# Two blocks of a network on one core: order of the S5 mixer's products, and two norms from one pass over x

**Profile.** One profiled execution on the slowest core, in us unless ns is written; L12 is line 12 of the kernel. 1 busy time (PEld: TensorE's weight loads), 2 busy tenths in 40 slices (PEclk: granted clock), 3 DMA queues, 4 the chain that ended last, 5 costly groups with the idle time before them and its releaser, 6 DMA issues. The chain is left out here.

```text
span 3144.6 us, 37640 instructions
## 1 busy us (share of the span) xinstructions
PE 2979.7 (95%) x15080; PEld 2479.0 (79%) x15080; DVE 1809.5 (58%) x2514; ACT 1100.3 (35%) x1569; POOL 402.6 (13%) x385
## 2 busy tenths in 40 slices
PE   5999998999998999999899899999899999999999
PEld 4777776788876878888767778888898887778887
DVE  7355436866675568778534665555774536654444
ACT  3222224323332333223323432333554435542322
POOL 0000001486760100000001000000000102100000
PEclk9999998999998999999898899999999999999999
DMA  6343222455555545555322444345553422023232
GB/s 260 128 139 101 101 94 88 129 162 186 188 199 187 189 165 177 173 169 173 100 74 76 145 136 133 130 138 162 167 182 121 132 94 72 25 88 101 94 98 83
DMA packets 123822, 421.00 MB, mean 134 GB/s; under 512 B 21520, under 2 KB 21520, under 8 KB 122880
## 3 DMA queue, kind: packets, MB, share of 16 engines
q1 hardware_dynamic: 102096, 369.67, 36.8%
q0 software_dynamic: 10480, 39.85, 3.8%
q10 hardware_dynamic: 11072, 9.07, 0.9%
HBM read 401.31 MB, written 19.86 MB: 134 GB/s over the span
## 5 line engine op out<-in xcount | busy, mean ns | idle before, releaser
L121 DVE TENSOR_TENSOR wl<-raw,wh 128x1024 fp32r<-128x1024 f32 x506 | 654.6, 1294 | 582.7 <-ACT wh L118 547.0
L112 PE MATMUL bk<-HH,wh 128*128 128x512 f32 x2176 | 863.8, 397 | 24.8 <-DVE HL L133 14.3
L112 PE MATMUL bk<-HL,wh 128*128 128x512 f32 x2176 | 857.1, 394 | 0.0
L112 PE MATMUL bk<-HH,wl 128*128 128x512 f32 x2176 | 855.6, 393 | 0.0
L118 ACT ACTIVATE wh<-raw 128x1024 fp32r<-128x1024 f32 x506 | 530.9, 1050 | 433.4 <-PE bk L112 420.9
L112 PEld LDWEIGHTS bk<-HH,wh 128*128 128x128 f32 x2176 | 414.8, 191 | 118.5 <-DVE HL L133 16.7
L112 PEld LDWEIGHTS bk<-HH,wl 128*128 128x128 f32 x2176 | 414.5, 191 | 87.7
L112 PEld LDWEIGHTS bk<-HL,wh 128*128 128x128 f32 x2176 | 415.0, 191 | 85.5 <-issue 0.7
L124 DVE CUSTOM_DVE_ANT_0 ttr<-ar,cB 128x1024 f32<-128x1024 f32 x240 | 315.7, 1316 | 2.2
L112 PE MATMUL bk<-gh,wh 128*128 128x512 f32 x704 | 274.5, 390 | 1.1 <-DVE gl L121 1.1
L112 PE MATMUL bk<-gh,wl 128*128 128x512 f32 x704 | 274.1, 389 | 0.0
(11 more groups left out here) (292 smaller groups left out, 3931.2 us busy)
## 6 DMA issues: line engine op xcount, KB each, us to landing
raw<-in_wts_dram SPq DMA_DIRECT2D x506, 512.0 KB, 3.6
ar<-in_ada_dram SPq DMA_DIRECT2D x176, 512.0 KB, 4.2
first<-in_ada_dram SPq DMA_DIRECT2D x16, 512.0 KB, 15.3
F_d<-CA POOLq DMA_DIRECT2D x8, 512.0 KB, 5.4
E_d<-stg POOLq DMA_DIRECT2D x16, 256.0 KB, 5.0
M_d<-K_d POOLq DMA_DIRECT2D x8, 512.0 KB, 10.6
EB<-E_d POOLq DMA_DIRECT2D x8, 512.0 KB, 4.6
EB<-M_d POOLq DMA_DIRECT2D x8, 512.0 KB, 5.2
```

The source lines that it names most:

```text
L112: return Nothing() if self.e is None else self.e.matmul(*a, **k)
L121: return Nothing() if self.e is None else self.e.tensor_tensor(*a, **k)
```

**Starting point.**

- time, median of 3 runs: 3140.8 us (3137.95 to 3156.52)
- profiled execution: its time, its span: 3146.43 us, 3144.6 us
- granted TensorE clock, mean: 0.962
- TensorE busy (matmul): 2979.7 us, 95%
- VectorE busy: 1809.5 us, 58%
- ScalarE busy: 1100.3 us, 35%
- GpSimd busy: 402.6 us, 13%
- multiply-and-reduce for the modulation, VectorE: 240 x 1316 ns, 315.7 us
- matmul waits for `Ux`: 14.3 us in three waits, the longest 6.2

**Task.**

```python
# S5 mixer, 64 groups of 16 channels, 64 states each
u = h @ w_in
s[t] = a * s[t-1] + B @ u[t]          # per group, complex
y = Re(C @ s) + d * u
out = ya * sigmoid(yb)                # ya, yb = gelu(y) @ w_glu

# at the change of blocks
x = x + g2 * conv_ffn(h, ...)         # end of the first block (f1)
x = rms_norm(x) * final_norm_g        # final norm ("fin")
h = rms_norm(x) * norm1_g * (1 + sc1) + sh1    # first norm of the second block ("e")

# modulation, for each of 4 layers: 6 x 1024 numbers
mod = silu(c) @ ada_w[layer] + ada_b[layer]
```

**Modification.**

- S5 on TensorE: projections 0 to 3, `past` and `own` of quarter 0, then all of projections 4 to 7, then `past` and `own` of quarter 1, `out(0)` and the rest as before. VectorE's splits are reordered to match.
- The four fetches of `Ux` move from ScalarE's DMA queue to GpSimd's, between the table loads.
- Final norm and first norm: for each tile ScalarE squares both x and x times the final gain. With r1 the final norm's factor and m the mean square of x times gain, the second norm's factor is 1/sqrt(m r1² + eps). x times (gain x modulation) is scaled by the product of both factors for `h`; x itself is scaled by the final norm's factor during the projections of the even mixer.
- In every norm with sums on GpSimd, tile 6 goes to TensorE's sums rather than to GpSimd's addition.
- `KNOTS` has other values.

```diff
-KNOTS = ((0, 0), (2, 16), (12, 24), (60, 48), (75, 48), (128, 82), (152, 90), (220, 144), (240, 150), (320, 180), (332, 192), (600, 192))
+KNOTS = ((0, 0), (2, 16), (12, 24), (58, 48), (76, 48), (122, 78), (138, 78), (152, 88), (212, 124), (222, 124), (240, 136), (260, 136), (318, 192), (600, 192))
...
 def norm_sum(e, n, b):
-    e.wait_ge(*pool.of(("ss", n.tag, 6)))
+    e.wait_ge(*pool.of(("ss", n.tag, 5)))
     token_sums(e, b, n.ssq[:, :n.t], w, True, False)
-    e.wait_ge(*act.of(("sq", n.tag, 7)))
-    token_sums(e, b, n.tm[1][:, :n.t], w, False, True).then_inc(*pe.up(("ms", n.tag)))
+    for j in (6, 7):
+        e.wait_ge(*act.of(("sq", n.tag, j)))
+        mm = token_sums(e, b, n.tm[j % 2][:, :n.t], w, False, j == 7)
+    mm.then_inc(*pe.up(("ms", n.tag)))
...
 # s5_pe
     past(0)
     own(0)
-    for _ in range(2):
-        next(g)
+    run(g)
     past(1)
     own(1)
-    run(g)
     out(0)
...
 # s5_act
-    for m in range(4):
+    for m in range(8):
         u(m)
-    fetch(0)
-    u(4)
-    u(5)
-    fetch(1)
-    u(6)
-    u(7)
-    fetch(2)
-    fetch(3)
...
 # s5_vec
     lo(e, base["s5u"] + 5 + 3)
+    lo(e, base["s5u"] + 7 + 3)
     scan(1)
-    lo(e, base["s5u"] + 7 + 3)
     scan(2)
...
 # s5_pool
     for n, (kind, bt) in enumerate(LOADS):
         sl = n % 5
+        for qr in {5: (0, 1), 9: (2,), 10: (3,)}.get(n, ()):
+            fetch(qr)
...
-n_e = norm("e", X, L, HH, HL, 2, (0, 1), [], direct=True, b=4)
+n_e = norm("e", X, L, HH, HL, 2, (0, 1), [], b=4)
...
+def twin_square(e, j):
+    norm_square(e, n_fin, j, vec, ("x", ("f1", "dn", len(BLOCKS) - 1), j))
+    if j > 2:
+        e.wait_ge(*pool.of(("sg", j - 2)))
+    e.activation(sqg[:, :] if j == 0 else pr[j % 2][:, :], X[:, j, :], ACT.Square, scale=vec_of("fng", j)).then_inc(*act.up(("sg", j)))
...
+def twin_pe(e):
+    claim(e, 5)
+    w = con("one1024")[:, 0:1]
+    e.wait_ge(*pool.of(("ss", "fin", 5)))
+    token_sums(e, 5, ssq[:, :], w, True, False)
+    e.wait_ge(*pool.of(("sg", 5)))
+    token_sums(e, 5, sqg[:, :], w, False, False, 4)
+    for j in (6, 7):
+        e.wait_ge(*act.of(("sq", "fin", j)))
+        token_sums(e, 5, tm[j % 2][:, :], w, False, False)
+        e.wait_ge(*act.of(("sg", j)))
+        mm = token_sums(e, 5, pr[j % 2][:, :], w, False, j == 7, 4)
+    mm.then_inc(*pe.up(("ms", "fin")))
+    claim(e, 4)
+    e.wait_ge(*vec.of("both"))
+    spread(e, 4, both, 4).then_inc(*pe.up(("turned", "e")))
+    bank[4] = (vec, ("xs", "e", 7))
+    spread(e, 5, n_fin.st, 4).then_inc(*pe.up(("turned", "fin")))
+    bank[5] = (vec, ("x", "fin", 7))
...
+def twin_vec(e):
...
+    norm_inverse(e, n_fin)
+    e.wait_ge(*vec.now())
+    e.tensor_tensor(n_e.st, BK[5][:, 4:8], n_fin.st, ALU.mult).then_inc(*vec.up())
+    e.wait_ge(*vec.now())
+    e.tensor_tensor(n_e.st, n_e.st, n_fin.st, ALU.mult).then_inc(*vec.up("again"))
+    norm_inverse(e, n_e)
+    e.wait_ge(*vec.now())
+    e.tensor_tensor(both, n_e.st, n_fin.st, ALU.mult).then_inc(*vec.up("both"))
...
+def fin_scale(e, j):
+    e.wait_ge(*pe.of(("turned", "fin")))
+    e.scalar_tensor_tensor(out=X[:, j, :], in0=X[:, j, :], scalar=vec_of("fng", j), in1=BK[5][:, :],
+                           op0=ALU.mult, op1=ALU.mult).then_inc(*vec.up(("x", "fin", j)))
...
-    fin_vec(e)
-    norm_vec(e, n_e)
-    even_vec(e, v_x, beside=lambda e, m: [norm_step_vec(e, n_ce, i) for i in CONTEXT.get(m, ())])
+    twin_vec(e)
+    even_vec(e, v_x, fin_scale, beside=lambda e, m: [norm_step_vec(e, n_ce, i) for i in CONTEXT.get(m, ())])
```

More of the change, by code:

```diff
@@ L430, in norm, with token_sums @@
             return n
-        def token_sums(e, b, src, w, start, stop):
+        def token_sums(e, b, src, w, start, stop, c0=0):
             for tt in range(src.shape[1] // 128):
-                mm = e.matmul(BK[b][:, tt:tt + 1], src[:, tt * 128:tt * 128 + 128], w, start=(start and tt == 0),
+                mm = e.matmul(BK[b][:, c0 + tt:c0 + tt + 1], src[:, tt * 128:tt * 128 + 128], w, start=(start and tt == 0),
                               stop=(stop and tt == src.shape[1] // 128 - 1))
@@ L962, in ret_pool @@
                     e.tensor_tensor(ssq[:, :], ssq[:, :], pr[j % 2][:, :], ALU.add).then_inc(*pool.up(("vsum", h, j)))
-            for j in range(1, 7):
+            for j in range(1, 6):
                 norm_add(e, n_f0, j)
@@ L1015, in ffn_act @@
                     hi(e, last_unit((f.tag, "dn", bi), m, n) + 2)
-                    if f.nxt is not None and bi == len(f.blocks) - 1:
+                    if f.nxt is n_fin and bi == len(f.blocks) - 1:
+                        twin_square(e, m)
+                    elif f.nxt is not None and bi == len(f.blocks) - 1:
                         norm_square(e, f.nxt, m, vec, ("x", (f.tag, "dn", bi), m))
@@ L1403, in u @@
                 e.dma_start(U_d[m].rearrange("(s x) (g c) -> (x g) s c", s=8, c=64), s.uS[m % 4][:, :].rearrange("p (s c) -> p s c", s=8)).then_inc(*d_u[m].up(("u", m)))
[L1405 to L1412, removed]
             def y(qr):
@@ L1525, in s5_pool, with fetch @@
             fence(e, "ffn0")
+            def fetch(qr):
+                for m in (2 * qr, 2 * qr + 1):
+                    e.wait_ge(*d_u[m].of(("u", m)))
+                e.dma_start(s.Ux[:, 16 * qr:16 * qr + 16, :].rearrange("p (m g) c -> p m (g c)", m=2),
+                            U_d[2 * qr:2 * qr + 2].rearrange("m p x -> p m x")).then_inc(*d_ux[qr].up(("ux", qr)))
             for n, (kind, bt) in enumerate(LOADS):
                 sl = n % 5
+                for qr in {5: (0, 1), 9: (2,), 10: (3,)}.get(n, ()):
+                    fetch(qr)
                 if n >= 5:
@@ L1549, in build @@
         n_fin = norm("fin", X, L, None, None, None, None, [])
-        n_e = norm("e", X, L, HH, HL, 2, (0, 1), [], direct=True, b=4)
-        def fin_vec(e):
-            norm_inverse(e, n_fin)
-            for j in range(8):
-                e.wait_ge(*pe.of(("turned", "fin")))
-                e.scalar_tensor_tensor(out=X[:, j, :], in0=X[:, j, :], scalar=vec_of("fng", j), in1=BK[n_fin.b][:, :], op0=ALU.mult, op1=ALU.mult).then_inc(*vec.up(("x", "fin", j)))
+        n_e = norm("e", X, L, HH, HL, 2, (0, 1), [], b=4)
@@ new lines, in build, with twin_add @@
+        both = nst[:, 96:100]
+        gains = nst[:, 104:112]
+        sqg = rs
+        def twin_square(e, j):
[3 more added lines that the diff above has]
+            e.activation(sqg[:, :] if j == 0 else pr[j % 2][:, :], X[:, j, :], ACT.Square, scale=vec_of("fng", j)).then_inc(*act.up(("sg", j)))
+        def twin_add(e):
+            for j in range(1, 6):
+                norm_add(e, n_fin, j)
+                e.wait_ge(*act.of(("sg", j)))
+                e.tensor_tensor(sqg[:, :], sqg[:, :], pr[j % 2][:, :], ALU.add).then_inc(*pool.up(("sg", j)))
@@ new lines, in twin_act, with scaled @@
+        def twin_act(e):
+            norm_root(e, n_fin, 5)
+            e.wait_ge(*vec.of("again"))
+            e.activation(n_e.st, n_e.st, ACT.Sqrt, bias=con("eps"), scale=1.0).then_inc(*act.up(("root", "e")))
+            for j in range(8):
+                norm_high(e, n_e, j)
+        def twin_vec(e):
+            need_mod(e, 2, 0)
+            need_mod(e, 2, 1)
+            e.tensor_tensor(gains, mods[:, 2, 8:16], vec_of("fng", 0, 8), ALU.mult).then_inc(*vec.up("gains"))
+            norm_inverse(e, n_fin)
+            e.wait_ge(*vec.now())
[5 more added lines that the diff above has]
+            e.tensor_tensor(both, n_e.st, n_fin.st, ALU.mult).then_inc(*vec.up("both"))
+            def scaled(j):
+                e.wait_ge(*pe.of(("turned", "e")))
+                if j >= 2:
+                    e.wait_ge(*act.of(("hh", "e", j - 2)))
+                    e.wait_ge(*vec.of(("h", "e", j - 2)))
+                e.scalar_tensor_tensor(out=tm[j % 2][:, :], in0=X[:, j, :], scalar=gains[:, j:j + 1], in1=BK[4][:, :],
+                                       op0=ALU.mult, op1=ALU.mult).then_inc(*vec.up(("xs", "e", j)))
+            scaled(0)
+            for j in range(8):
+                if j < 7:
+                    scaled(j + 1)
+                norm_low(e, n_e, j)
@@ L2135, in tensor_program @@
             ffn_pe(e, f1)
[L2136 to L2139, removed]
+            twin_pe(e)
             def context(e, m):
@@ L2182, in scalar_program @@
             ffn_act(e, f1)
[L2183 to L2186, removed]
+            twin_act(e)
             def context(e, m):
@@ L2238, in gpsimd_program @@
             e.dma_start(dc[:, :], d["dftc"]).then_inc(*d_ev.up("even"))
-            for j in range(1, 7):
-                norm_add(e, n_fin, j)
+            twin_add(e)
             end(pool, "f1")
```

**Forecast.** TensorE, busy for 95% of the span, was taken to bound the kernel. Gains of 11.5 us at the change of blocks, 13.5 in S5 and 3 at other norms summed to 28, from 3141 to 3113 us, range 3099 to 3131.

**After the run.** New time over old: 0.9845, so faster.

The kernel after takes 3098.01 us (median of 4 runs, 3094.08 to 3102.55) against 3146.98 us for the kernel before in the same comparison (4 runs, 3137.95 to 3156.52): a ratio of 0.9845, 95% interval 0.9824 to 0.9866, or some 49 us less. The profiled executions have spans of 3092.3 and 3144.6 us, 52.3 us apart. The forecast was 28 us, from 3141 to 3113.

A forecast was written before the change was run, and what follows sets the result against it.

The forecast's parts named there:

- S5: In the S5 mixer, TensorE waits 14.3 us for carried inputs; earlier fetches and projections in between were to win 13.5 us.
- A change within 1%: The whole kernel's time staying within 1% of before: chance 0.54, against 0.42 for faster by over 1%.
- the two places: Where TensorE stands idle: between the final norm and the next norm (11.5 us), and at carried-input waits (13.5 us).
- the spread of the modulation products: Moving modulation products among weight units was taken as neutral, with no gain or loss in the sum.
- the other norms: Norms elsewhere drop one GpSimd addition and order sums better: about 0.7 us at some five exposed ones, 3 us.
- Idle time was taken for all that can be won: Across the kernel, TensorE is busy 95% of the span, so time can only be won where it stands idle.
- the change of blocks: From the final norm's reciprocal to the next norm's first scaling: about 15 us saved, 3.4 returned, net about 11.5.
- Removing a pass over x: Between the final norm's reciprocal and the next norm's first scaling, 18.4 us apart, about 15 us would go.
- The sums over tokens: Two more sets now end the path between the two norms; at 1.71 us each they return 3.4 us.
- the store ahead of the first fetch: Before the first carried-input fetch, its last store lands about 4.5 us after issue, so GpSimd could fetch at about 960.
- The loss that was feared: Table loads delaying carries on GpSimd's queue and products making VectorE late in the third feed-forward: about 3155 us, chance 0.04.

**Why the forecast of 3113 us was too high.**

The kernel came to 3098.01 us, 49 us below the kernel before as timed beside it (3146.98; 3140.8 when the forecast was made), where 28 were forecast. A change within 1% had been held more likely than the gain of 1.5% that came. The direction and the two places were right; the main cause of the gap is one term that was taken as zero, the spread of the modulation products over the weight units, worth 13 us by itself. By stage, the two profiled executions are 24 us further apart than forecast: 11 in the stages that the spread changed, 6.5 at the two places that were priced, 7.5 in the retention stage by a scatter of the clock, which is luck, and 2 elsewhere, less the 3 forecast for the other norms.

**The spread of the modulation products was taken as neutral.** That is the step that failed. The forecast gave no reason for it. The same products move from one stage to another, and they turned out not to be free wherever VectorE has idle time. With the old spread put back into the kernel after, it took 3123.08 us, 25 us more; with the new spread alone in the kernel before, 3134.32 against 3147.2, 13 us less. The context's stages show why. They handle 256 tokens, so TensorE's part of a weight unit is half as long. In the output projection of the context's even mixer a ring sets the pace, in which VectorE writes a tile, ScalarE squares it and splits the next weight unit, and VectorE finishes the split: one turn took 3.12 us without products and 5.54 with two. Taking 14 products out of this mixer brought it from 104.1 to 94.4 us, 4.8 of that in the ring. Taking 5 out of the start of the context's feed-forward brought that from 88.3 to 80.6; with the old spread put back it took 84.9, so some 3.4 of the 7.7 came by the clock (0.94 before, 0.98 in both others). In the first third of f2, which works on 512 tokens, 48 products instead of 12 cost 8.7 us. The last two thirds of f1 also shed products, for 2.4 us.

**The parts were added as if each stood alone.** With the old spread, the three other parts brought 20 us (3143.13 to 3123.08), and the new spread alone brought 13; together they brought 49, so about 16 came only with both (49 - 20 - 13), give or take 12 by the intervals of the three comparisons. One piece of that is shown: taking both norms from one pass puts a second square into a ring of the same kind at the end of f1, and with two products in the same turn that turn takes 7.45 us and the last third of f1 123.1 us instead of 114.2, where in the kernel before the old spread cost it 2 us (116.2). A second lies in S5 with the first third of f1, which took 340.9 us with the old spread and 334.6 with the new, at clocks of 0.93 and 0.95. The rest may be scatter of the clock: the one run with the old spread put back that was granted 0.971 took 3108.09 us, 10 to 14 more than the runs of the kernel after at that clock.

**Idle time was taken for all that can be won.** The forecast held that time can only be won where TensorE stands idle, and gave the clock no price. Idle time fell by 26.9 us and busy time by 25.4, as the mean granted clock rose from 0.962 to 0.971. Of the 25.4, 12.5 lie at the change of blocks, where four sets of sums are gone and the others run at the higher clock, 5.2 in the retention stage, which is luck, and 4.5 in S5. That the idle time alone is near the forecast 28 is chance, as its parts were sized otherwise.

**The change of blocks, forecast at 11.5 us.** The mechanism was right and one term mis-sized. Removing a pass over x was to free 15 us, and from the first reciprocal to the first scaling 15.9 went (18.4 to 2.5). The sums over tokens were to take back 3.4, at 1.71 us a set. That pace was read in a stretch in which TensorE was granted half its clock; in the new place a set takes 0.9 us, two of the six run before the last square is there, and from the end of the last write to x to the root it is 4.7 us after and 5.0 before, so nothing was taken back. The pace is a matter of the clock: with the old spread put back the same six sums follow a wait of 5.57 us and take 1.73 us each at half clock. With the two passes put back, the stage took 198.2 us instead of 185.2, so the part is worth about 13 us at its place; by whole times it was 8.7.

**S5, forecast at 13.5 us.** The waits for the carried inputs fell from 14.3 to 0.7 us, as forecast. The 4.5 us for the store ahead of the first fetch had been read from rows of the fetch itself, and came out all the same: the fetch went 4.5 us after the store. The stage gained 16.1 us between the two kernels, but not as the forecast had it: TensorE's idle time fell by only 11.6, as 4.9 us of waits for the scan came forward where there had been 0.6, and 4.5 us went with the clock, which no longer fell to 0.50 in those waits. With the old order put back the kernel took 20.7 us more and the stage 19.5, of which 10.4 are idle time and 9.1 busy time at a clock of 0.91 instead of 0.95. So a wait of TensorE cost more than its own length here, and that 13.5 came near 16.1 is in part luck.

**The other norms, forecast at 3 us.** With one tile's addition put back on GpSimd in all of them the kernel took 3097.48 us, so this was worth nothing measurable, and by stage about 1 us. The 0.7 us a norm had no row behind it.

**The loss that was feared** came in part: the table loads on the shared queue cost one wait of 1.2 us in S5, and the products moved into f2 cost 8.7 us there, with one wait of 5.5 us for VectorE. The context's stages repaid that twice over (9.7 and 7.7 us).

**What to carry to other kernels.**

Background work that fills an engine's gaps is not free because that engine is 60% busy: ask in each stage what the turn of the dependence ring is with it and without it, and put it where another engine's work is longest, which need not be free either (36 more products cost 8.7 us in f2). A duration read in a stretch of half clock holds only there; divide it into work and clock before using it elsewhere. Compare idle and busy time of the bounding engine apart, with the clock beside them: half of this gain was busy time. When several parts share one engine's slack, forecast them together and test each both undone and alone, since the two differ by what the parts do for one another.

**What the runs showed that was not expected.**

The clock scatters between executions with the same instructions. In the retention stage, the kernel after and the one with the two passes put back have the same instructions up to 500 us; a stretch of it took 108.3 us in the one trace at a clock of 1.00 and 112.7 in the other at 0.95, with nearly equal busy time on VectorE and ScalarE:

```profile
210.30:318.60 108.30, 102.99 (x448) 81.65 (x447) 57.22 (x76) 29.00 (x39) 7.71 (x6) 1.00 0.37 117
```

```profile
210.80:323.50 112.70, 107.38 (x448) 84.88 (x447) 57.38 (x77) 29.07 (x39) 7.71 (x6) 0.95 0.37 113
```

By the end of the retention stage they were 7.2 us apart (508.3 and 515.5 us). So the 7.5 us that the retention stage shows between before and after is within what the clock alone does there, and is not put down to the change. It also means that a profiled pair can be read by stage to some tenths of a microsecond where the clock agrees (the last two thirds of f1 took 228.5 us in all five kernels with the new spread), while whole times of one kernel differ by 5 to 22 us.
